# A two-block attention kernel with VectorE's and ScalarE's work reordered around TensorE's tiles

**Profiler page.** One profiled execution on the slowest core, in us unless ns is written; L12 is line 12 of the kernel. 1 busy time (PEld: TensorE's weight loads), 2 busy tenths in 40 slices (PEclk: granted clock), 3 DMA queues, 4 the chain that ended last, 5 costly groups with the idle time before them and its releaser, 6 DMA issues.

```text
span 1798.7 us, 28913 instructions
## 1 busy us (share of the span) xinstructions
PE 1758.5 (98%) x10281; PEld 1525.7 (85%) x10281; DVE 1066.0 (59%) x2443; ACT 912.5 (51%) x2010; POOL 54.1 (3%) x81
## 2 busy tenths in 40 slices
PE   6999999999999999999999999999999999989899
PEld 5788888888877888898888988889888898877898
DVE  5466767676675334565645546465564655666876
ACT  4466656666574224444545455454544545454443
POOL 1000000000001000000000000000000000000000
PEclk9999999999999999999999999999999999999999
DMA  6433333333325444331322222222222222223441
GB/s 196 126 92 107 98 94 106 92 98 100 91 82 139 135 134 129 103 91 52 95 83 73 82 68 80 84 66 82 72 83 82 73 82 73 79 75 108 159 149 53
DMA packets 283942, 173.85 MB, mean 97 GB/s; under 512 B 16176, under 2 KB 272368, under 8 KB 283840
## 3 DMA queue, kind: packets, MB, share of 16 engines
q1 hardware_dynamic: 267136, 151.08, 28.8%
q0 software_dynamic: 15632, 20.56, 4.9%
q10 hardware_dynamic: 1088, 1.08, 0.3%
HBM read 156.86 MB, written 14.66 MB: 95 GB/s over the span
## 4 chain that ended last, share of the span: by engine, by line
PE 77%; DVE 9%; ACT 6%; issue 3%; ACTq 2%; DMA 1%; DVEq 0%; SPq 0%
PE G L640 63%; PE G L935 3%; ACTq L1506 2%; PE S L1021 1%; DVE wsum L2342 1%; ACT wh L1186 1%; PE O L1039 1%; DVE wl L2350 1%; DVE wl L1741 1%; PE G L752 1%; DMA raw<-in_swa_w_in 1%; PE S L742 1%; PE G L766 1%; PE S L741 1%; ACT wh L1695 1%
## 5 line engine op out<-in xcount | busy, mean ns | idle before, releaser
L640 PE MATMUL G<-xh,wh 128*128 128x512 f32 (+1 forms) x2432 | 792.1, 360 | 3.9 <-DVE xl L1758 2.0
L640 PE MATMUL G<-xl,wh 128*128 128x512 f32 (+1 forms) x2432 | 765.4, 349 | 0.0
L640 PE MATMUL G<-xh,wl 128*128 128x512 f32 (+1 forms) x2432 | 763.0, 348 | 0.0
L640 PEld LDWEIGHTS G<-xh,wh 128*128 128x128 f32 x2432 | 426.6, 189 | 64.9 <-issue 4.8
L640 PEld LDWEIGHTS G<-xh,wl 128*128 128x128 f32 x2432 | 423.6, 188 | 60.9
L640 PEld LDWEIGHTS G<-xl,wh 128*128 128x128 f32 x2432 | 423.9, 188 | 51.2 <-issue 2.6
L1741 DVE TENSOR_TENSOR wl<-raw,wh 128x512 fp32r<-128x512 f32 x472 | 319.4, 688 | 248.4 <-ACT wh L1186 246.0
L1186 ACT ACTIVATE wh<-raw 128x512 fp32r<-128x512 f32 x472 | 284.1, 620 | 16.5 <-PE G L640 8.2
L1563 ACT ACTIVATE att<-att,st 128x144 f32<-128x144 f32 (+3 forms) x64 | 36.9, 577 | 119.8 <-DVE wmeta L2195 68.5
L1289 ACT ACTIVATE p<-S,rq 128x256 f32<-128x256 f32 (+1 forms) x128 | 50.1, 444 | 44.7 <-PE S L742 43.2
L1299 ACT ACTIVATE p<-p,st 128x257 f32<-128x257 f32 (+1 forms) x128 | 60.6, 482 | 0.0
(11 more groups left out here) (316 smaller groups left out, 2312.6 us busy)
## 6 DMA issues: line engine op xcount, KB each, us to landing
raw<-in_w_in SPq DMA_DIRECT2D x112, 512.0 KB, 4.0
raw<-in_swa_w_in SPq DMA_DIRECT2D x68, 512.0 KB, 8.8
raw<-in_swa_w_out SPq DMA_DIRECT2D x32, 512.0 KB, 4.3
raw<-in_w_in POOLq DMA_DIRECT2D x8, 1024.0 KB, 8.1
raw<-in_w_out SPq DMA_DIRECT2D x6, 1024.0 KB, 6.9
spare<-in_w_out SPq DMA_DIRECT2D x6, 1024.0 KB, 6.5
rel_rows<-mixed POOLq DMA_DIRECT2D x16, 383.0 KB, 19.5
mixed<-in_x SPq DMA_DIRECT2D x4, 1024.0 KB, 13.5
```

What stands on the lines that cost most here:

```text
L640: mm = pe.matmul(d, w[:, slot, k, :], v[:, k, a:b], start=(first and n == 0), stop=(last and n == 2))
```

**Old kernel.**

- median of 3 runs: 1802.08 us (1800.97 to 1802.23)
- the profiled execution's own time: 1800.38 us
- its span in the trace: 1798.7 us
- PE busy: 1758.5 us (98%)
- PEld busy: 1525.7 us (85%)
- DVE busy: 1066.0 us (59%)
- ACT busy: 912.5 us (51%)
- PE's share of the chain that ended last: 77%
- DVE's and ACT's share of that chain: 9% and 6%

**Computes.**

```python
# first block: q, k, v, gate = split(rms_norm(x) @ swa_w_in); window softmax with sink and bias
x = x + (o * silu(gate)) @ swa_w_out
# second block
proj = rms_norm(concat([meta, x])) @ w_in            # sb_q, sb_k, sb_v, sb_g, df_q, df_k, df_v, df_g
dq, dk = partial_rope(rms_norm(df_q)), partial_rope(rms_norm(df_k))
sb_o = stick_breaking(sb_q, sb_k, sb_v)              # exp(log_beta + tail) @ v
df_o = rms_norm((softmax(dq0 @ dk0) - lam * softmax(dq1 @ dk1)) @ df_v)
mixed = concat([sb_o * silu(sb_g), df_o * silu(df_g)])
out = x + mixed @ w_out
```

**Patch.** In the heads, `sq_l`, the low part of the squares for a norm, is subtracted at point 0 ahead of a weight quarter instead of at point 1 behind it, and DVE's second gate product is at point 2 instead of 0. In both output products' fronts the attention steps stand ahead of weight quarters and input chunks; in the second one the last gate's steps move from n = 2 to later. DVE makes the first token sum before the splits of the third output tile, the other three before those of the fourth, and all four low parts before `y_add(3, 1, 1)`. From the fifth output column on, odd columns are transposed into bank O instead of T.

```diff
-        T_LOW = {"s1": 1, "s2": 2, "s3": 3, "a22": 4}
+        T_LOW = {"s1": 1, "s2": 3, "s3": 2, "a22": 4}
...
+        def y_bank(c):
+            return O[:, :] if c > Y_FAST and c % 2 else T[:, :]
...
             def out_transpose(c, half):
...
-                after(pe, y_sum, c)
+                after(pe, y_sum, c if c < Y_FAST + 1 else c - 1)
+                dst = y_bank(c)
                 for t in range(NB):
-                    mm = pe.transpose(T[:, P * t:P * t + P], src[:, P * t:P * t + P], ident)
+                    mm = pe.transpose(dst[:, P * t:P * t + P], src[:, P * t:P * t + P], ident)
...
             def out1_front():
                 for n in range(KC - 2):
+                    if n in SWA_REST:
+                        swa_step(4 * UNITS - 1, 3, SWA_REST[n])
                     if n in QUARTER_AT:
                         split(T_OUT1 // 2, 1, QUARTER_AT[n], out_loaded(OUT1_LOADS, 0, 1))
                     if n + AHEAD < KC - 1:
                         out1_chunk(n + AHEAD)
-                    if n in SWA_REST:
-                        swa_step(4 * UNITS - 1, 3, SWA_REST[n])
...
             out2_front()
+            t_high(0)
+            t_high(1)
+            out2_copy(0, 0, 0)
             for quarter in range(4):
                 split(T_OUT2 // 2 + 1, 1, quarter, out_loaded(OUT2_LOADS, 1, 1))
-            out2_copy(0, 0, 0)
+            t_high(2)
             out2_copy(1, 0, 1)
-            t_high(0)
-            fast_split(0)
-            fast_split(1)
+            t_high(3)
+            for e in range(4):
+                fast_split(e)
             out2_copy(2, 1, 0)
-            fast_split(2)
-            fast_split(3)
-            t_high(1)
-            t_high(2)
-            t_high(3)
             fast_split(4)
...
-                    if p == 1:
+                    if p == "low":
                         after(dve, n_raw, 2 * count)
                         V.tensor_tensor(sq_l[:, 0:width], chain_sq[:, 0:width], sq_h[:, 0:width].bitcast(F32),
                                         ALU.subtract).then_inc(df_lo, 1)
...
                     V.tensor_tensor(gate[:, :], G[:, two[0], :], rs2[:, META:ALL], ALU.mult).then_inc(e_raw, 1)
+                if name in ("dfg", "sbg") and p == 2:
+                    gate = dsg if name == "dfg" else ssg
+                    n = 2 * h + (1 if name == "dfg" else 2)
                     after(dve, e_gate, 3 * n)
                     V.tensor_tensor(gate[:, :], gate[:, :], gate_e[:, :], ALU.mult).then_inc(used[name], 1)
...
                         if ti == 3:
                             df_split(h, p)
+                        if ti and p == 0:
+                            finish(h, ti - 1, "low")
...
                 for n in range(KC - 2):
+                    for m in (2 * n + 2, 2 * n + 3):
+                        if m == 24:
+                            finish(N2 - 1, len(TILES2) - 1, 2)
+                        if m < 28:
+                            sb_step(N2 - 1, m)
+                    if n == 3:
+                        finish(N2 - 1, len(TILES2) - 1, 0)
                     if n in QUARTER_AT:
                         split(T_OUT2 // 2, 1, QUARTER_AT[n])
                     if n + AHEAD < KC - 1:
                         out2_chunk(n + AHEAD)
-                    if n == 2:
-                        finish(N2 - 1, len(TILES2) - 1, 0)
-                    for m in (2 * n + 2, 2 * n + 3):
-                        if m < 28:
-                            sb_step(N2 - 1, m)
                 mixed_lo(LATE, 2 * KC)
+                t_add(0)
                 for quarter in range(4):
                     split(T_OUT2 // 2 + 1, 0, quarter)
...
             out2_front()
+            t_add(1)
+            t_add(2)
+            t_add(3)
             for quarter in range(4):
                 split(T_OUT2 // 2 + 1, 1, quarter)
-            t_add(0)
-            t_add(1)
+            t_low(0)
             y_add(2, 1, 0)
-            t_add(2)
-            t_add(3)
-            t_low(0)
             for e in range(4):
                 fast_split(e)
+            t_low(1)
+            t_low(2)
+            t_low(3)
             y_add(3, 1, 1)
-            t_low(1)
             fast_split(4)
...
-                    if j == 0 and n in (1, 2):
-                        t_low(n + 1)
             fast_out(FAST - 1, 6)
```

More of the change, by code:

```diff
@@ L952, in last_transpose @@
                     pe.wait_ge(y_raw, Y_FAST + 7 * (FAST - 1) + 5)
-                    pe.wait_ge(y_sum, KC - 1)
+                    pe.wait_ge(y_sum, KC - 2)
                 else:
                     pe.wait_ge(y_raw, Y_FAST + 7 * FAST)
+                    pe.wait_ge(y_sum, KC - 1)
                 for t in (2 * part, 2 * part + 1):
-                    mm = pe.transpose(T[:, P * t:P * t + P] if part else O[:, P * t:P * t + P],
+                    mm = pe.transpose((O if part else T)[:, P * t:P * t + P],
                                       chain_rs[:, P * t:P * t + P], ident)
@@ L1661, in out2_front @@
                 for n in range(KC - 2):
+                    for m in (2 * n + 2, 2 * n + 3):
+                        if m < 28:
+                            sb_step(N2 - 1, m)
+                    if n == 5:
+                        finish(N2 - 1, len(TILES2) - 1, 0)
                     if n in QUARTER_AT:
@@ L1679, in out2_copy @@
                 after(act, y_out[half], 16 * i)
-                A((gate_raw if half else gate_e)[:, :], T[:, :], ACT.Copy).then_inc(y_sum, 1)
+                A((gate_raw if half else gate_e)[:, :], y_bank(c), ACT.Copy).then_inc(y_sum, 1)
             def t_high(n):
-                row, cols = ((0, slice(0, TH)), (KH, slice(TH, TOK)), (0, slice(TH, TOK)), (KH, slice(0, TH)))[n]
-                act.wait_ge(t_sum, (1, 3, 2, 4)[n])
+                row, cols = ((0, slice(0, TH)), (0, slice(TH, TOK)), (KH, slice(TH, TOK)), (KH, slice(0, TH)))[n]
+                act.wait_ge(t_sum, n + 1)
                 A(th[:, row:row + KH, cols], mixed[:, row:row + KH, cols], ACT.Copy).then_inc(split_hi, 1)
@@ L1700, in last_copy @@
                     act.wait_ge(y_out[1], 16 * (KC // 2 - 1))
-                A(gate_raw[:, TH * part:TH * part + TH], (T if part else O)[:, TH * part:TH * part + TH],
+                A(gate_raw[:, TH * part:TH * part + TH], (O if part else T)[:, TH * part:TH * part + TH],
                   ACT.Copy).then_inc(y_sum, 1)
             out2_front()
+            t_high(0)
+            t_high(1)
+            out2_copy(0, 0, 0)
             for quarter in range(4):
                 split(T_OUT2 // 2 + 1, 1, quarter, out_loaded(OUT2_LOADS, 1, 1))
-            out2_copy(0, 0, 0)
+            t_high(2)
             out2_copy(1, 0, 1)
-            t_high(0)
-            fast_split(0)
-            fast_split(1)
+            t_high(3)
+            for e in range(4):
+                fast_split(e)
             out2_copy(2, 1, 0)
-            fast_split(2)
-            fast_split(3)
-            t_high(1)
-            t_high(2)
-            t_high(3)
             fast_split(4)
@@ L1963, in out1_front @@
                 for n in range(KC - 2):
+                    if n in SWA_REST:
+                        swa_step(UNITS - 1, 4 * UNITS - 1, 3, SWA_REST[n])
                     if n in QUARTER_AT:
@@ L1967, in out1_front @@
                         mixed_lo(n + AHEAD, n + AHEAD + 1)
-                    if n in SWA_REST:
-                        swa_step(UNITS - 1, 4 * UNITS - 1, 3, SWA_REST[n])
                 mixed_lo(KC - 1, KC)
@@ L2255, in sb_step @@
                 if m == 27:
+                    after(dve, used["sbg"], h + 1)
                     after(dve, b_pv, 5 * h + 5)
@@ L2322, in t_add @@
                 dst, plus, minus = ((b11, b12, b11), (b12, b22, b12), (b22, b22, b11), (b21, b21, b22))[n]
+                if n == 0:
+                    dve.wait_ge(split_lo, 2 * KC)
                 if n >= 2:
```

**Estimate beforehand.** With PE busy for 98% of the span, the change could only take away PE's waits: 1802.1 - 4.8 - 4.5 - 2.2 - 2.0 - 2.0 + 1.0 = 1787.6, so about 1788 us, with a range of 1781 to 1796.

**After the run.** New time over old: 0.9971, so close to no change.

The changed kernel took 1796.85 us (median of 8 runs, 1794.98 to 1797.58) against 1802.15 us beside it: 5.3 us less, a ratio of 0.9971 (95% interval 0.996 to 0.9981). The forecast was 1788 us, in a range of 1781 to 1796.

What follows compares the result with a forecast made beforehand.

Steps and rivals of the forecast that it cites:

- Norm, 4.8 us off: In the heads: the norm's product waited for `sq_l` once per head, 5.3 us in all; the earlier subtraction takes off 4.8.
- The second front, 4.5 us off: Second output product's front: two waits of 2.6 and 2.5 us behind splits, chunks and gate functions; moving steps takes off 4.5.
- 1 us of new waits: Added against the savings: 1 us, mostly for the gate's functions, which now meet wider attention steps.
- Second bank, 2.2 us off: Output transposes: five waited 2.4 us for ACT's copy out of T; a second bank takes off 2.2.
- First fast pair, 2.0 us off: First fast pair waited 4.1 us for `fast_out`; half stays, shared by that column's transpose and second product; 2.0 off.
- Granted clock, 2.0 us off: Around the first fast pair's gap the clock was 0.80 and 0.77; with shorter waits it should hold, 2.0 off.
- The way to slower: Two low parts, 4.6 us, delay `y_add(3, 1, 1)`, other waits return: near 1807 us; chance of over 0.2% slower 0.03.

**Why the prediction was wrong.**

The forecast of a faster kernel held, but 14 us were forecast and 5.3 came. The main cause: two of the waits that the change took from TensorE came up again at later steps that VectorE's order held back, one in every head and one at the first fast pair. With both taken away as well the kernel took 1785.44 us, 11.4 us less than the changed kernel.

- **Norm, 4.8 us off: 0.4 to 1.0 us.** The norm's matrix product waited for `sq_l` once per head, and the forecast took these waits off the time. The step that failed is that a wait taken away on TensorE shortens the head. The norm's waits did fall from 5.3 to 0.2 us, as forecast, but they moved to two later steps of each head. The larger is the value rows' transpose, 13 us later: ScalarE issues four rotation transfers, then copies weight quarters; VectorE subtracts a quarter, does three rotation operations and only then writes the value rows. TensorE's new waits there sum to 4.4 us. The other is the stick-breaking product that needs `later_l`. The starts of TensorE's products in the traces show the move (means of the second to eighth head; for `later_l` the seven heads whose stick-breaking runs inside the next head): the norm's product starts 0.13 us behind the one ahead of it instead of 0.86, the value rows' transpose 0.86 instead of 0.47, and the `later_l` product 0.46 instead of 0.05. So 0.73 us were taken away in a head and 0.80 came up again. Putting the low part back cost 0.4 to 1.0 us in the heads of the traces, and both later delays shrank to their old size; putting the value rows ahead of the rotation gave 6.1 us (1790.70 us), and the transpose then starts 0.23 us behind. Some of these 6.1 us lay open in the kernel before too, as its 0.47 us show; how much of them needs the early low part was not run.
- **The second front, 4.5 us off, and 1 us of new waits: at most 1 to 2 us.** This is the last stick-breaking head between the chunks of the first two output tiles, with two waits of 2.6 and 2.5 us. The step that failed is that the waits taken away there stay away. The 5.1 us of waits became 4.6 us of smaller ones at later steps of the same attention chain. In the timeline of the changed kernel ScalarE's three gate functions, 1.9 us, and an input chunk now stand ahead of a 272-column step, for which TensorE stood 1.4 us; the forecast had 1 us for this, and the further 3.2 us of waits for VectorE's `lk_l` had no term. With the old order back alone the kernel took 1798.73 us, 1.9 us longer, with overlapping intervals. In the traces the front fell only from 39.22 to 38.17 us, and a fall of the granted clock in the old one, to 0.92 and 0.66 in two stretches of 4 us, is enough to explain that: with the changed front and the same waits, but the clock at 0.58 in one such stretch, it took 39.74 us. At full clock the old order would have taken about 37.6 us (an estimate, 39.22 less 1.6), no longer than the new one. The clock fell in the front of both traces with the old order and of one in six with the new; whether the old order's longer waits, up to 2.6 us, bring this on is not shown.
- **Second bank, 2.2 us off: 2.8 us.** This step held: the output transposes, which waited for ScalarE's copy out of their one bank, now have two. No transpose waits for a copy any more, and from the fifth column's transpose to the fifteenth's the span fell by 2.8 us, with the clock at 1.00 in both traces. This was not undone by itself.
- **First fast pair, 2.0 us off: nothing.** The step that failed is that half of the wait stays. The old wait of 4.1 us went and one of 5.4 us came, and the stretch up to the fifth column's transpose took 52.97 us against 52.86. The forecast placed the three sums in VectorE's idle time and did not follow what the quarters behind them release: the buffer into which the pair's weights are loaded. The load was issued 5.4 us later, ScalarE stood 5.0 us for it, and VectorE 5.98 us behind ScalarE. With the fourth output tile's weight quarters ahead of the sums the wait fell to 0.3 us and the kernel took 1791.29 us.
- **Granted clock, 2.0 us off: nothing.** It fell to 0.59 and 0.56 in two stretches of 4 us around the new wait, as to 0.60 and 0.55 around the old one. With the weight quarters ahead of the sums it held at 1.00. The forecast tied it to shorter waits, and the wait became longer.
- **The way to slower** had the low parts hold back the fourth column's addition, by two of them, 4.6 us; three are new ahead of it, 6.69 us in the changed kernel. That wait is the one which came, at 5.4 us, but the low parts' place was not its cause: with the addition ahead of them the kernel took 1798.36 us, and the wait stood at the pair's third product, 7.3 us.

**What to carry to other kernels.**

Before a wait of the busiest engine is taken off the sum, follow the engine that ended it to the next thing it hands over: if that is not earlier too, the wait moves there. When work is moved ahead in an engine's order, ask what the work behind it releases, a buffer for a transfer above all, since the engine may stand idle for that transfer later. A trial that undoes one part (0.4 to 1.0 us) shows what that part gave, and one that lifts the next limit (6.1 us) shows what was held back behind it. Before a small difference between two traces is put down to an order of work, compare the granted clock of the same stretch in both.

**What the runs showed of the hardware.**

A recorded wait of TensorE cost more than its length. Lifting the value rows' 4.4 us, by putting them ahead of the rotation, gave 6.1 us in the heads; from the first head's value rows to the eighth's, seven heads, the span fell from 773.20 to 768.45 us, 0.68 us per head, where the wait recorded for one head is 0.46 us, and the 0.17 us recorded for `later_l` stayed. One head's rows show where the rest lies, first of the changed kernel, then with the value rows ahead:

```profile
1201.61 0.40 PE L644 MATMUL G<-xh,wl 128*128 128x512 f32 x1
1202.46 0.66 PE L992 MATMUL G<-mats,chain_raw 128*128 128x128 f32 x4 [0.46 <-DVE chain_raw L2071]
```

```profile
1198.25 0.39 PE L644 MATMUL G<-xh,wl 128*128 128x512 f32 x1
1198.48 0.60 PE L992 MATMUL G<-mats,chain_raw 128*128 128x128 f32 x4
```

Without a wait the transposes start 0.23 us behind the start of the product ahead, although that product's record lasts 0.39 us: the records of successive products overlap. With the wait they start 0.85 us behind, 0.62 us later, but the idle time is counted from the end of the record and shows 0.46. The four transposes then take 0.66 us instead of 0.60. The 0.62 and 0.06 us make up the 0.68.

Around the first fast pair the granted clock also fell after the waits, towards the lower of its two levels (1.2 of 2.4 GHz, half): 0.71 and 0.50 in two stretches of 4 us, shown below, when the fourth column's addition stood ahead of the low parts and TensorE waited 7.3 us. With the weight quarters ahead of the token sums, and waits of 0.3, 1.1 and 0.4 us, it stayed at 1.00.

```profile
1670.00:1674.00 4.00, 0.00 (x0) 0.00 (x0) 3.30 (x5) 2.01 (x4) 0.00 (x0) 0.71 0.00 0
1674.00:1678.00 4.00, 3.90 (x18) 3.91 (x19) 3.30 (x6) 1.67 (x3) 0.00 (x0) 0.50 0.24 70
```

The Trainium skill ("TensorE: Matmul & The Clock Gate", section "Part 1: The HAM clock gate (the "warmup" mystery)") names the same two levels; a mean of 0.50 over one whole stretch agrees with it.

A transfer that ScalarE issues takes up ScalarE's own time: four rotation transfers in a row occupied its queue for 2.63 us in the changed kernel, and its next work began behind them.

```profile
1194.98 2.63 ACTq L1512 DMA_DIRECT2D chain_rs<-dfk  x4
1197.72 0.60 ACT L1621 ACTIVATE att<-S 128x512 f32<-128x512 f32 x1 [3.70 <-issue]
```
